# A two-layer mLSTM / short-convolution trunk on eight cores: bfloat16 prefix, weight placement, norm sums and last norm changed together

**Profile.** How to read it: one execution, slowest core, us unless ns; L and a number is a source line. 1 busy time by engine, 2 the same in 40 slices (tenths; PEclk the granted TensorE clock), 3 DMA queues, 4 the chain that set the end, 5 groups by cost and what they waited for, 6 DMA issues and landing times.

```text
span 1659.9 us, 30146 instructions; the slowest of 8 cores (1651.3 to 1659.9 us)
## 1 busy us (share of the span) xinstructions
PE 1579.3 (95%) x10148; PEld 944.8 (57%) x10148; DVE 1207.3 (73%) x2272; ACT 721.2 (43%) x1392; POOL 431.6 (26%) x490
## 2 busy tenths in 40 slices
PE   3699999999899999999999999999999999999995
PEld 2456788787555555555555555555555555555552
DVE  2444666656789888878778865568998888787796
ACT  2323665665364444534445222222644444344452
POOL 2011121101452222222244400122522222122444
PEclk9899999999799999999999999999999999999997
DMA  9807300000660070340230060320410702400014
GB/s 211 208 2 118 86 2 2 2 2 2 96 96 1 1 115 1 47 69 1 41 62 1 10 93 1 50 47 1 71 26 1 115 1 39 78 1 1 1 63 141
DMA packets 52342, 79.01 MB, mean 48 GB/s; under 512 B 2144, under 2 KB 40416, under 8 KB 52192
## 3 DMA queue, kind: packets, MB, share of 16 engines
q0 software_dynamic: 36080, 51.46, 20.2%
q1 hardware_dynamic: 16112, 25.62, 5.1%
HBM read 120.16 MB, written 8.39 MB: 77 GB/s over the span
## 4 chain that ended last, share of the span: by engine, by line
PE 89%; DVE 3%; issue 2%; DMA 2%; SPq 2%; ACT 1%; POOL 0%; DVEq 0%; ACTq 0%; POOLq 0%
PE B L336 88%; SPq L373 2%; DVE SC L366 1%; DMA RA<-l_w_in 1%; DMA X<-xp 1%; PE B L340 1%; DVE X L366 1%; ACT SC L352 0%; DVE CX L366 0%; DVE SC L356 0%; DVE CX L356 0%; DVE X L356 0%; POOL SC L356 0%; ACT L352 0%; DVE RA L361 0%
## 5 line engine op out<-in xcount | busy, mean ns | idle before, releaser
L336 PE MATMUL B<-CX,RA 128*128 128x413 bf16 (+4 forms) x5888 | 1027.2, 326 | 9.5 <-DMA RA<-l_w_in 3.0
L336 PEld LDWEIGHTS B<-CX,RA 128*128 128x128 bf16 x5888 | 572.3, 98 | 393.6 <-issue 15.4
L366 DVE SCALAR_TENSOR_TENSOR SC<-B,vecs,SC 128x411 f32<-128x411 f32 (+1 forms) x880 | 550.5, 643 | 83.8 <-ACT SC L352 44.0
L352 ACT ACTIVATE SC<-B,vecs 128x411 f32<-128x411 f32 (+1 forms) x440 | 304.1, 693 | 453.0 <-PE B L336 451.5
L336 PE MATMUL B<-SC,RA 128*128 128x411 bf16 (+3 forms) x2372 | 426.1, 329 | 2.3 <-DVE SC L356 2.1
L356 POOL TENSOR_TENSOR SC<-SC 128x411 bf16<-128x411 bf16 (+1 forms) x220 | 207.7, 945 | 541.6 <-DVE SC L366 318.0
L336 PEld LDWEIGHTS B<-SC,RA 128*128 128x128 bf16 x2372 | 231.2, 98 | 168.7 <-issue 3.3
L356 DVE TENSOR_TENSOR X<-X,B 128x411 f32<-128x411 f32 (+3 forms) x436 | 250.7, 582 | 97.5 <-PE B L336 93.6
L356 POOL TENSOR_TENSOR SC<-X 128x411 bf16<-128x411 f32 (+5 forms) x192 | 167.7, 890 | 476.4 <-PE B L336 380.6
L352 ACT ACTIVATE SC<-SC 128x411 bf16<-128x411 f32 (+9 forms) x485 | 205.8, 431 | 107.3 <-DVE SC L356 56.5
L352 ACT ACTIVATE SC<-B 128x512 bf16<-128x512 f32 (+9 forms) x140 | 73.2, 526 | 211.5 <-PE B L336 201.2
(11 more groups left out here) (64 smaller groups left out, 601.5 us busy)
## 6 DMA issues: line engine op xcount, KB each, us to landing
RA<-l_w_up POOLq DMA_DIRECT2D x8, 1536.0 KB, 18.6
RA<-l_w_up POOLq DMA_DIRECT2D x8, 1280.0 KB, 16.4
X<-xp SPq DMA_DIRECT2D x16, 512.0 KB, 10.5
RA<-l_w_in POOLq DMA_DIRECT2D x8, 1024.0 KB, 19.0
X<-xm SPq DMA_DIRECT2D x7, 1024.0 KB, 19.8
RA<-l_w_down POOLq DMA_DIRECT2D x4, 1536.0 KB, 29.8
RA<-l_w_down POOLq DMA_DIRECT2D x4, 1280.0 KB, 25.0
y<-X SPq DMA_DIRECT2D x3, 1644.0 KB, 6.7
```

The costliest lines, as they stand in the source:

```text
L336: P.add("pe", lambda e: e.matmul(out, lhsT=lhsT, rhs=rhs, start=start, stop=stop), reads, writes, cost=cost or max(0.026, free(out) / 2400.0))
L352: P.add("act", lambda e: e.activation(out=out, in_=in_, func=func, **kw), reads, writes, cost=cost, table=table, glue=glue)
L366: P.add("dve", lambda e: e.scalar_tensor_tensor(out=out, in0=in0, scalar=scalar, in1=in1, op0=op0, op1=op1), reads, writes, cost=0.16 + 0. ...
```

**Timings so far.**

| | before |
|---|---|
| time, median of 3 runs | 1662.27 us (1660.36 to 1683.46) |
| profiled execution, its own time | 1661.55 us |
| its span, slowest core | 1659.9 us |
| TensorE (PE) busy | 1579.3 us, 95% |
| VectorE (DVE) busy | 1207.3 us, 73% |
| ScalarE (ACT) busy | 721.2 us, 43% |
| GpSimd (POOL) busy | 431.6 us, 26% |
| HBM read, written | 120.16 MB, 8.39 MB |

**Computes.**

```python
def mlstm_mixer(x, w_in, b_gates, head_norm, w_out):      # 4 heads, dqk 128, dv 256
    proj = x @ w_in                                       # q, k, v, o gate, 8 gate columns
    ...
    b = jnp.cumsum(lf, axis=-1)
    logD = b[..., :, None] - b[..., None, :] + li[..., None, :]
    ...
    num = jnp.einsum('bhts,bhsv->bhtv', sk, vb) + sc[..., None] * jnp.einsum('bhtd,bhdv->bhtv', qb, C)
    den = jnp.sum(sk, axis=-1) + sc * jnp.einsum('bhtd,bhd->bht', qb, n)
    hb = num / jnp.maximum(jnp.abs(den), jnp.exp(-m_t))[..., None]
    ...
    C_new = decay[..., None, None] * C + jnp.einsum('bhs,bhsd,bhsv->bhdv', w, kb, vb)
    n_new = decay[..., None] * n + jnp.einsum('bhs,bhsd->bhd', w, kb)
    ...
    return (head_rmsnorm(hs) * o_gate) @ w_out

def short_conv_mixer(x, w_in, conv_w, conv_b, w_out):
    bgate, cgate, xin = split3(x @ w_in)                  # 1024 each
    return (bgate * causal_dwconv(cgate * xin, conv_w, conv_b)) @ w_out

def conv_ffn(x, w_up, conv_w, conv_b, w_down):            # D_FF 2816
    u = causal_dwconv(x @ w_up, conv_w, conv_b)           # width 3
    return (jax.nn.silu(u[..., :D_FF]) * u[..., D_FF:]) @ w_down

for i in range(2):
    x = x + mixers[i](rmsnorm(x, mix_norms[i]), *mix_params[i])
    x = x + conv_ffn(rmsnorm(x, ffn_norms[i]), *ffn_params[i])
return rmsnorm(x, final_norm)
```

**Modification.**

- The prefix tiles are loaded by GpSimd's queue, which converts float32 to bfloat16, two tiles in a transfer, straight to where they are used. The tile is not scaled by 1/rms any more: 1/rms enters the gates (`pre_GK`), k's weight, where it stands squared as its logarithm `lm` (`pre_w`), and the sum of k uses a column `rq` of rms in place of ones.
- All mixer weights are loaded up front, w_q and w_k, w_v, and the gate columns into three regions of their own; the up and the down weights of the first FFN group are loaded apart, the first from chunk 14 on.
- Norm sums are taken over the eight feature blocks by GpSimd additions in float32, then by one matmul (for the last tile of the last norm, still eight). In the mixer GpSimd squares, after it ScalarE.
- The first three norms of FFN 0 start at chunks 7, 15 and 16. The last chunk's state update is left out, since nothing reads it. Work of the chunk chain gets a higher priority (`boost`).
- The last step's tile finishes its forerunner after the second block; the last norm's output goes out in three parts, its scaling is shared with GpSimd and ScalarE, and an `Exp` ahead of it loads the table.
- FFN groups have other sizes (4, 6, 6, 6 and 6, 5, 5, 6 blocks); buffers are placed otherwise.

```diff
 NFB = 22
 EPS = 1e-6
 SLOT = 18432
-FFN_GROUPS = [(0, 5), (5, 10), (10, 16), (16, 22)]
+FFN_GROUPS = [[(0, 4), (4, 10), (10, 16), (16, 22)], [(0, 6), (6, 11), (11, 16), (16, 22)]]
 SC_GROUPS = [(0, 4), (4, 8)]
 TILES = [(4, 415), (415, 826), (826, 1237), (1237, 1648), (1648, 2056)]
 XB = 413
...
+        uacc = CX[:, 5352:5880].bitcast(F32)
+        usq = [CX[:, 5880 + 264 * i:6144 + 264 * i] for i in range(2)]
...
+        rq = bm.b(NPC)
+        XH = 1032
+        xt = [X[:, i // 2, XH:XW].bitcast(BF16)[:, 1024 * (i % 2):1024 * (i % 2) + 1024] for i in range(NPC)]
...
+        def load_xt(m):
+            out = X[:, m, XH:XW].bitcast(BF16).rearrange("p (c d) -> p c d", c=2)
+            DMA("pool", out, xp[256 * m:256 * (m + 1), :].rearrange("(c p) d -> p c d", p=128), [], ["xt%d" % m], "xt%d" % m)
...
         def load_x(U):
             c0, n = units[U]["c0"], units[U]["n"]
-            wk = xkeys(c0, c0 + n)
-            if c0 >= XH:
-                wk = wk + pre_keys
-            DMA("sp", X[:, :, c0:c0 + n], xmv[:, :, c0:c0 + n], [], wk, "xld%d" % U)
-        for j in range(2):
-            load_xs(NPC - 1 - j, j % NXS)
+            DMA("sp", X[:, :, c0:c0 + n], xmv[:, :, c0:c0 + n], [] if U > 1 else ["xt%d" % (4 - 2 * U)], xkeys(c0, c0 + n), "xld%d" % U,
+                after=xt_keys if c0 >= XH else ())
         DMA("pool", cb[:], cb_d, [], ["cb"], "cb")
-        DMA("pool", Wq[:, :, 2048:2056], w0v[:, :, 3072:3080], [], ["w_g"], "w_g")
-        DMA("pool", Wq[:, :, 512:1024], w0v[:, :, 512:1024], [], ["w_k"], "w_k")
-        for j in range(2, NXS):
-            load_xs(NPC - 1 - j, j % NXS)
+        load_xt(7)
+        DMA("pool", Wg, w0v[:, :, 3072:3080], [], ["w_g"], "w_g")
+        for hf in range(2):
+            DMA("pool", Wqk[:, 4 * hf:4 * hf + 4, 512:1024], w0v[:, 4 * hf:4 * hf + 4, 512:1024], [], ["w_k%d" % hf], "w_k%d" % hf)
+        for m in range(6, -1, -1):
+            load_xt(m)
+        DMA("pool", Wv, w0v[:, :, 1024:2048], [], ["w_v"], "w_v")
+        DMA("pool", Wqk[:, :, 0:512], w0v[:, :, 0:512], [], ["w_q"], "w_q")
+        DMA("pool", Wo, w0v[:, :, 2048:3072], [], ["slot1a"], "slot1a")
+        DMA("pool", Wout, kview(w0_out), [], ["slot1b"], "slot1b")
+        load_x(0)
+        load_x(1)
...
         def pre_load(j):
             P.lbl = "pre_load(%d)" % j
-            b, s, i = j % NXS, psm[j % 4], NPC - 1 - j
-            ACT(xt[i], xs[b], AF.Square, ["xs%d" % b], ["xt%d" % i, "pss%d" % (j % 4)], scale=1.0 / 32.0, accum_out=s["ss"][:, 0:1])
-            ACT(s["rs"][:, 0:1], s["ss"][:, 0:1], AF.Ln, ["pss%d" % (j % 4)], ["prs%d" % (j % 4)], bias=EPS)
-            ACT(s["rs"][:, 1:2], s["rs"][:, 0:1], AF.Exp, ["prs%d" % (j % 4)], ["prs%d" % (j % 4)], scale=-0.5)
-            TS(xt[i], xs[b], s["rs"][:, 1:2], ALU.mult, ["xs%d" % b, "prs%d" % (j % 4)], ["xt%d" % i])
-            if j + NXS < NPC:
-                load_xs(NPC - 1 - j - NXS, b)
+            s, i, q = psm[j % 4], NPC - 1 - j, j % 4
+            ACT(pjunk[j % 2], xt[i], AF.Square, ["xt%d" % (i // 2)], ["pj%d" % (j % 2), "pss%d" % q], scale=1.0 / 32.0, accum_out=s["ss"][:, 0:1])
+            ACT(s["lm"][:, 0:1], s["ss"][:, 0:1], AF.Ln, ["pss%d" % q], ["plm%d" % q], bias=EPS)
+            ACT(s["rs"][:, 0:1], s["lm"][:, 0:1], AF.Exp, ["plm%d" % q], ["prs%d" % q], scale=-0.5)
+            ACT(rq[:, i:i + 1], s["lm"][:, 0:1], AF.Exp, ["plm%d" % q], ["rq%d" % i], scale=0.5)
...
         def pre_T(j):
             P.lbl = "pre_T(%d)" % j
-            i, p = NPC - 1 - j, j % 2
-            bk = 2 + p
+            i, p = NPC - 1 - j, j % NXT
+            bk = 2 + j % 2
             for kc in range(KC):
-                TR(bankbf[bk][:, kc * 128:(kc + 1) * 128], xt[i][:, kc * 128:(kc + 1) * 128], ["xt%d" % i], ["B%d" % bk])
+                TR(bankbf[bk][:, kc * 128:(kc + 1) * 128], xt[i][:, kc * 128:(kc + 1) * 128], ["xt%d" % (i // 2)], ["B%d" % bk])
             TT(xT[p], k3(bankbf[bk][:, 0:1024], KC), bcl(vec[:, V_G:V_G + KC], KC, 128), ALU.mult, ["B%d" % bk, "vec"], ["xT%d" % p])
...
+                MM(banks[bk][:], xT[p][:, kc, :], Wqk[:, kc, 512:1024], kc == 0, kc == KC - 1, ["xT%d" % p, "w_k%d" % (kc // 4)], ["B%d" % bk])
+            STT(s["gl"], banks[7][:, 0:8], s["rs"][:, 0:1], vec[:, V_BG:V_BG + 8], ALU.mult, ALU.add, ["B7", "vec", "prs%d" % q], ["pgl%d" % q])
...
         def pre_w(j):
             P.lbl = "pre_w(%d)" % j
-            i, p, s, q = NPC - 1 - j, j % 2, psm[j % 4], j % 4
+            i, s, q = NPC - 1 - j, psm[j % 4], j % 4
+            bk = 4 + j % 3
             MM(banks[7][:, 8:12], trir, s["l4"], True, False, ["cf", "pl4%d" % q], ["B7"])
             MM(banks[7][:, 8:12], ones_f, lacc, False, True, ["cf", "lacc"], ["B7"])
-            TT(s["A"], s["gl"][:, 0:4], banks[7][:, 8:12], ALU.subtract, ["pgl%d" % q, "B7"], ["pA%d" % q])
+            STT(s["A"], s["gl"][:, 0:4], s["lm"][:, 0:1], banks[7][:, 8:12], ALU.subtract, ALU.subtract, ["pgl%d" % q, "plm%d" % q, "B7"], ["pA%d" % q])
             TT(lacc, lacc, s["l4"], ALU.add, ["lacc", "pl4%d" % q], ["lacc"])
             ACT(s["w"], s["A"], AF.Exp, ["pA%d" % q], ["pw%d" % q])
-            TT(k3(pkw[i], 4), k3(banks[4 + p][:], 4), bcl(s["w"], 4, 128), ALU.mult, ["B%d" % (4 + p), "pw%d" % q], ["pkw%d" % i])
...
-        for j in range(NPC + 3):
+            TT(k3(pkw[i], 4), k3(banks[bk][:], 4), bcl(s["w"], 4, 128), ALU.mult, ["B%d" % bk, "pw%d" % q], ["pkw%d" % i])
+        for j in range(NPC + 2):
             if j < NPC:
                 pre_load(j)
+                pre_T(j)
             if 1 <= j <= NPC:
-                pre_T(j - 1)
-            if 2 <= j <= NPC + 1:
-                pre_GK(j - 2)
-            if j >= 3:
-                pre_w(j - 3)
-            if j == 8:
-                load_x(0)
-                DMA("pool", Wq[:, :, 1024:2048], w0v[:, :, 1024:2048], ["xt%d" % (NPC - 1 - 8)], ["w_v"], "w_v")
-                DMA("pool", Wq[:, :, 0:512], w0v[:, :, 0:512], [], ["w_q"], "w_q")
-                load_x(1)
+                pre_GK(j - 1)
+            if j >= 2:
+                pre_w(j - 2)
+        BOOST = 150
         bgq = []
...
                     P.lbl = "normU_sq(%d)" % U
-                    xin = X[:, kc, c0:c0 + n]
-                    TT(sqs[kc][:, 0:n], xin, xin, ALU.mult, xkeys(c0, c0 + n, [kc]), ["sq%d" % kc], eng="pool")
+                    xin, xk, b2 = X[:, kc, c0:c0 + n], xkeys(c0, c0 + n, [kc]), kc % 2
+                    if kc == 0:
+                        TT(uacc[:, 0:n], xin, xin, ALU.mult, xk, ["uacc"], eng="pool")
+                        return
+                    TT(usq[b2][:, 0:n], xin, xin, ALU.mult, xk, ["usq%d" % b2], eng="pool")
+                    o, ok = (uacc, "uacc") if kc < KC - 1 else (usq[b2], "usq%d" % b2)
+                    TT(o[:, 0:n], uacc[:, 0:n], usq[b2][:, 0:n], ALU.add, ["uacc", "usq%d" % b2], [ok], eng="pool")
                 return f
             def mm():
                 P.lbl = "normU_mm(%d)" % U
                 bk = fbank()
-                for kc in range(KC):
-                    MM(banks[bk][:, 0:n], invd_bf[:], sqs[kc][:, 0:n], kc == 0, kc == KC - 1, ["sq%d" % kc, "invd"], ["B%d" % bk])
+                MM(banks[bk][:, 0:n], invd_bf[:], usq[1][:, 0:n], True, True, ["usq1", "invd"], ["B%d" % bk])
                 ACT(rstd[:, 0:n], banks[bk][:, 0:n], AF.Ln, ["B%d" % bk], ["rstd"], bias=EPS)
                 ACT(rstd[:, 0:n], rstd[:, 0:n], AF.Exp, ["rstd"], ["rstd"], scale=-0.5)
...
+                MM(banks[6][:, h:h + 1], pkw[i][:, h * 128:(h + 1) * 128], rq[:, i:i + 1], j == 0, j == NPC - 1, ["pkw%d" % i, "rq%d" % i], ["B6"])
         CP(n_f, banks[6][:, 0:4], ["B6"], ["nf"])
         CP(n_bf, n_f, ["nf"], ["nbf"])
         tick(99)
-        DMA("pool", Wo, w0v[:, :, 2048:3072], [], ["slot1a"] + xt_keys, "slot1a")
-        DMA("pool", Wout, kview(w0_out), [], ["slot1b"] + xt_keys, "slot1b")
         for gi in range(4, 8):
             QK(0, gi)()
...
+            last = KC - 1
             def step(kc):
                 def f():
-                    if kc < KC:
-                        P.lbl = "normT_sq(%d)" % k
-                        xin = X[:, kc, a:b]
-                        TT(sq2[kc % NSQ][:, 0:n], xin, xin, ALU.mult, xkeys(a, b, [kc]), ["nsq%d" % (kc % NSQ)], eng="pool")
-                    if kc >= LAG:
-                        m = kc - LAG
-                        P.lbl = "normT_mm(%d)" % k
-                        MM(banks[bk][:, 0:n], invd_bf[:], sq2[m % NSQ][:, 0:n], m == 0, m == KC - 1, ["nsq%d" % (m % NSQ), "invd"], ["B%d" % bk])
+                    P.lbl = "normT_sq(%d)" % k
+                    xin, xk = X[:, kc, a:b], xkeys(a, b, [kc])
+                    b2 = kc % len(sq2)
+                    o, ok = (acc, "nacc") if kc == 0 and not tail else (sq2[b2], "nsq%d" % b2)
+                    if nx["act"]:
+                        ACT(o[:, 0:n], xin, AF.Square, xk, [ok])
+                    else:
```

(143 more changed lines are left out.)

124 lines of the change are left out of this document (60 added, 64 removed).

**Forecast.** The kernel was taken as bound by TensorE except at prefix, join, norm sums and tail. Gains of 30 + 12 + 33 + 12 = 87 us lead from 1662 to about 1575, with overlap 1578 us, range 1552 to 1608.

**Effect.** The edit saved 3.1% of the run time.

The changed kernel takes 1610.11 us (median of 4 runs, 1609.34 to 1611.61) against 1662.64 us for the kernel before: 52.5 us less. The ratio is 0.969, with a 95% interval of 0.9671 to 0.9709, so the gain is clear. It is smaller than the 84 us forecast, and the time lies just above the range. Some executions of every kernel are slower, with one die at a lower granted clock; from here on a kernel's time is the median of its other executions, which makes it 1662.27 us before and a gain of 52.2 us.

The account below looks back on a forecast made before the run.

Parts of the forecast that it names:

- the prefix: Start to 83 us: tiles arrive converted ahead of w_v, TensorE's idle 40.1 us shrinks to about 10, gain 30 us.
- the join of mixer and FFN: From 415 to 456 us: up weights loaded and norms done during the mixer take 12 us off.
- the norm sums: 224 matmuls become 35; the 189 removed are worth 29 to 56 us, taken as 33.
- the tail: After TensorE's end at about 1638: tile 3 ahead, table preloaded, output split remove about 12 of 22 us.
- some overlap: Between the four terms: overlap moves the forecast from about 1575 to 1578 us.
- the upper bound of 56 us: Norm sums: highest worth of the 189 removed matmuls, from the main group's 0.30 us each; the range was 29 to 56.
- moving tile 3's scaling ahead: In the tail: takes 7.04 us of tile 3's scaling from behind TensorE's end, part of the 12 us.
- strongest way to the other side: At stage changes: serial GpSimd additions stall TensorE, ScalarE's squares delay evictions, eating all gains: 1670 us.

**Why the prediction was wrong.**

The forecast was 1578 us with a range up to 1608, and 1610.1 us were measured. It added up four terms: 30 us for the prefix, 12 for the join of mixer and FFN, 33 for the norm sums and 12 for the tail, less some overlap. The prefix and the join came out as forecast, in part by luck. The norm sums gave about 7 us of their 33 and the tail about 4 of its 12, and these two hold the 32 us that are missing.

- **The norm sums are the term that failed.** The forecast took 33 us, "since FFN stages are full of TensorE work": every removed matmul was to give its time back. With 112 of the 189 put back, in the FFN and convolution stages, the kernel took only 8.8 us more, and with 56 others put back, in the mixer, it took 2.0 us less. The other 21, of the first three FFN norms, were not tried. The 112 are worth 16.8 us of TensorE's busy time; taken out, they left 7.9 us of idle TensorE behind. Two causes can be seen. First, in FFN steps that carry a norm VectorE is as close to the limit as TensorE. A full step of 6 blocks has 24 convolution taps of 0.64 us (15.4 us), 8 additions to X of 0.58 us (4.6 us) and, with a norm, 8 scalings of about 0.8 us (6.5 us), 26.5 us together, beside steps of 25.3 us without a norm. In FFN 0's last group TensorE's busy time fell from 132.0 to 128.1 us, and the group's length only from 132.0 to 131.3. With one convolution tap left out, the same 112 matmuls cost 15.7 us in place of 8.8. In the convolution stage, where VectorE is busy 70%, 38 of them cost 6.3 us with all taps, their full 0.17 us each. Second, GpSimd work slows VectorE: a scaling of 256 columns takes 476 ns alone and 829 beside a GpSimd instruction, and the additions raised the number that meet one in the mixer from 18 of 56 to 39 of 48. How the loss in the FFN steps divides between the two causes was not separated.
- **The evidence was in the profile.** The forecast had counted a matmul's time by TensorE's busy share, 95%, and by a group mean of 0.30 us. Busy TensorE does not show that TensorE alone sets a step's length; VectorE's work had to be summed for a step with a norm and not over the span, where it was busy 73%. And the 0.30 us were the busy time of matmuls that often stand alone between others, while one in the dense stream takes 0.17 us, so that the upper bound of 56 us could not be reached.
- **The main cause of the gain is the prefix**, as forecast: the kernel before with this part of the change alone took 1632.9 us against 1663.2 us, 30 us less (ratio 0.9813). The forecast's way to that number did not hold. It had TensorE's 40.1 us of idle time in the first 83 us shrink to about 10, with the tiles there after some 31 us; the last tile landed at 53.0 us (before 78.5), and 23.9 us stayed idle. Up to the first chunk the part alone saved 18.1 us of idle time on core 5, and 10.2 us more of busy time for the same matmuls, with a granted clock of 0.99 in place of 0.93, which was not in the sum. That 30 came out is luck in part. What had held the tiles up was also misread, as freed buffers and weight loads: first of all it was four loads of X in the same queue, which kept the sixth tile from being issued before 31.3 us.
- **The join of mixer and FFN** was put at 12 us, 8.1 of idle TensorE and 8 of low clock in a window of 41 us. With the late weight load and the late norms put back the changed kernel took 11.0 us more. The clock part is seen: from 415 to 456 us it was 0.75 before and is 0.99 after. The idle part is not: from chunk 14 to the third FFN 0 group TensorE was idle 10.6 us before and is idle 10.9 us after. The stage is 12.8 us shorter because TensorE's busy time fell by 13.1 us, with the higher clock and with some 46 fewer matmuls, among them norm sums.
- **The tail** was put at 12 us. By the trace it gave 4.2 us from the start of the last tile's up-projections. The step that moving tile 3's scaling ahead takes 7 us off the path forgot that on the same engines it now stands before the last product and between SiLUs: three table loads of 1.28 us, and a GpSimd scaling that the last product waits for. And the last norm's scaling, shared with GpSimd, takes 4.91 us where VectorE alone took 4.52.
- The forecast's strongest way to the other side was that GpSimd's additions and ScalarE's squares would stall TensorE and eat all gains. Such a stall exists at the start of FFN 0, where from 402 to 408 us TensorE is busy 1.75 us of 6, beside 5.71 us of GpSimd squares and additions and 5.79 us of VectorE; it cost some microseconds, not 87.
- The parts add up to 52.3 us (30.3 for the prefix, 11.0 for the join, 8.8 less 2.0 for the norm sums, 4.2 for the tail), beside 52.2 measured. That close is chance: the 21 matmuls, the group sizes and the priorities are in none of them. The mixer from chunk 0 to chunk 14 is 1.8 us longer than before, and its cause is open: putting its matmuls back did not shorten it (239.3 us), and the new priorities were not tried alone.

On the slower VectorE instructions the Trainium skill has a rule, in SBUF — State Buffer, section "Who interferes with whom": a VectorE instruction with two SBUF inputs contends with a GpSimd instruction that reads SBUF, and one with at most one SBUF input does not, outside VectorE's 2-port performance modes. This case's trace agrees on the first part and on inputs in PSUM: the scaling of two SBUF inputs takes 476 ns alone and 829 beside GpSimd work, and the state update with an input in PSUM 473 ns either way. A `TENSOR_SCALAR` with one tensor input in SBUF was slowed too, from 345 to 635 ns in the median, and no run shows whether it ran in such a mode.

**What to carry to other kernels.**

Before work is taken off the busiest engine, sum the second engine's work for just those steps that the removed work stands in; where the two are within a few per cent, part of the removed work comes back as idle time. Work moved to GpSimd is not free even where GpSimd is a quarter busy: look at what VectorE reads from SBUF beside it, and count how many of its instructions will meet GpSimd's. Where tiles come late, read the queue in order of time before blaming buffers: here other loads stood ahead of them.

**What the runs showed that was not expected.**

- A VectorE instruction of 128x4 elements on SBUF operands, usually 0.16 us, took 0.83 us when GpSimd was at work, here at 399.29 us of the changed kernel beside GpSimd squares of about 1.2 us each (the first fence is VectorE's timeline, the second GpSimd's). The kernel before has such a case too, of 0.94 us.

```profile
399.29 0.83 DVE L365 SCALAR_TENSOR_TENSOR SC<-SC 128x4 f32<-128x4 f32 x1
```
```profile
397.70 2.39 POOL L355 TENSOR_TENSOR SC<-X 128x411 bf16<-128x411 f32 x2
400.06 2.22 POOL L355 TENSOR_TENSOR SC<-SC 128x411 f32<-128x411 f32 x2
```

- The additions cost time ahead of the mixer, not in it. With the mixer units' additions taken out and their matmuls put back, chunk 0 began 3.8 us earlier (131.4 against 135.2 us, medians of the cores); TensorE's wait for VectorE shortly before it fell from 3.0 to 0.6 us. The mixer itself became 1.7 us longer, so that 2.0 us were left at the end of the kernel.
